# Attention values taken in blocks of 1024 columns, three of eight weight units by seven block products, in a one-core fp32 decoder layer

## The chip, the cores and the metric

The kernel runs on one core of a Trainium2 chip. Its time is the device time of one execution in microseconds (us), and a kernel is judged by the median of several executions. TensorE multiplies matrices, VectorE (DVE in the rows) and ScalarE (ACT) work on rows of 128 partitions, SyncE (SP) issues the weight transfers, and GpSimd (POOL) has no part in the work.

## The reference

One hybrid layer for 256 tokens of width 2048, in float32. One projection gives queries, keys and values of three dilated attention groups, two gate paths, the input of a pooling branch and two merging gates.

```python
h = jnp.einsum('bsd,de->bse', x, w_in)
q, k, v, z_attn, u_pool, z_pool, g_pre = jnp.split(h, idx, axis=-1)
# three groups (window, dilation) = (128,1), (512,4), (2048,16), eight heads of 128
o = sum over groups of softmax(lse)[g] * dilated_window_attention(q_g, k_g, v_g)
y_attn = o * silu(z_attn)
y_pool = causal_pool_mixer(u_pool, w_pool, pool_scale) * silu(z_pool)
g_attn, g_pool = sigmoid(g_pre + b_gate) split in two
merged = g_attn * (y_attn @ w_proj_attn) + g_pool * (y_pool @ w_proj_pool)
out = layer_norm(alpha * x + merged @ w_out, ln_gamma, ln_beta)
```

## The kernel before

Every float32 product is made of three matmuls: each operand is split into a high and a low part (w_hi and w_lo, xt's two halves), and high*high, high*low and low*high are added in PSUM (`product`, L493 to L495). Weights stream from memory in chunks of 128 x 2048 through a ring of three buffers. SyncE loads w_raw, ScalarE makes w_hi (L870, L976), VectorE makes w_lo = w_raw - w_hi (L1064, L1287), both in halves of 1024 columns and two chunks ahead of TensorE. ScalarE begins the next chunk when TensorE has finished the one two places before it, and a new load waits until w_lo of the chunk in its buffer is done.

The first part runs over eight heads, numbered 0 to 7. A head takes six chunks for the queries and keys of three groups. Each is a matmul with the weights standing and 512 token columns moving (L501) and a short one for the low part (L507). ScalarE then copies one half of the sum out of PSUM (corr, L885) and VectorE adds the other (L1078), which frees the bank; the semaphore `proj_free` counts these, and TensorE waits before chunk n+2 until chunk n is out (`next_bank`). Then come u_pool, z_pool and z_attn. Six of the eight heads (0, 1, 2, 4, 5, 6) also take four chunks of values: four tiles of 128 columns for all 256 tokens, eight products a chunk, so 24 value chunks and 192 products in all. Heads 3 and 7 take none.

After the queries and keys TensorE makes the scores. VectorE adds the mask and takes the maximum (`masked_max`, L1109 to L1126), ScalarE the exponential (L902), VectorE normalises (`normalise`, L1131, L1133), TensorE turns the probabilities (`turn_probs`, L589, L594), ScalarE and VectorE split them (pt, L917, L1171), and TensorE multiplies them with the values (`mix`, L630, L632). Between the steps TensorE works on the other chunks of the head. In a head with values the scores come after the first value chunk and the turning after the fourth. In heads 3 and 7 the scores stand inside the u_pool chunk, the turning behind z_pool, and the mixing behind z_attn. Both engines work in program order; on VectorE the pooling (`pool`, L1140 to L1152) stands between the normalising and the split of the probabilities.

After head 7, `pool_map` multiplies the pooled rows with their map, and then four gate blocks follow, one for each 1024 columns of the merging gates. A gate block takes eight pairs of weight tiles. A whole pair, "C", is eight products. A pair "S" is made by seven products of blocks with sums of weights and sums of tokens (Strassen's scheme in Winograd's form); it takes two places in the ring, a raw and a summed one (`seven_products`), and VectorE makes four sums of 512 columns in w_raw for it (L1297 to L1301) and splits 3584 weight columns in place of 2048. PATTERNS gives the order: one S in the first gate block, three in each of the others. The sums of tokens (x_sums) are made once, at the start of the first gate block (`make_combos`, L1263 to L1276). The projections and the output follow.

Of the kernel before, what the change touches and what calls it, by code (L numbers as in the profile page):

```python
# [27 lines left out]
P = 128  # L28
# [37 lines left out]
PATTERNS = ('CCCCCSCC', 'CCSCSCSC', 'CCSCSCSC', 'CCSCSCSC')  # L66
GATES = len(PATTERNS)
# [3 lines left out]
QK, V_GROUP, V_CHUNKS, V_TILES = 2 * GROUPS, 4, 4, 6  # L71
# [3 lines left out]
def groups_by(h):  # L75

    return -(-GROUPS * (h + 1) // V_GROUP)


def has_values(h):  # L80
    return groups_by(h) > groups_by(h - 1)


def a_chunks(h):
    return A_BANKED + V_CHUNKS * has_values(h)


def z_attn_at(h):

    return QK + V_CHUNKS if has_values(h) else QK + 2  # L90


def u_pool_at(h):
    return z_attn_at(h) + 1 if has_values(h) else QK


def z_pool_at(h):
    return u_pool_at(h) + 1

# [34 lines left out]
SCORES_AFTER, SOFTMAX_SUM = QK, QK + 1  # L134
VALUE_PARTS = [TT * sum(len(value_runs(g)) for g in range(before)) for before in range(groups_by(A_STEPS - 1) + 1)]
# [6 lines left out]
FIRST_TOGETHER, A_TOGETHER = 2, 1  # L142

# [17 lines left out]
def pairs_of(g):  # L161

    row, seven = PATTERNS[g], PAIRS - COMBINED
# [14 lines left out]

WHOLE, RAW, SUMS = range(3)


def b_items():

    kinds = {n: (WHOLE,) for n in range(CHUNKS)}
    for g in range(GATES):
        kinds.update({gate_chunk(g) + p: (RAW, SUMS) for p, (seven, _) in enumerate(pairs_of(g)) if seven})
    return [(kind, n) for n in range(CHUNKS) for kind in kinds[n]]


ITEMS = b_items()  # L190
# [9 lines left out]
def sevens_end(g):  # L200

    return max(ITEM[gate_chunk(g) + p] for p, (seven, _) in enumerate(pairs_of(g)) if seven) + 2


def layer_kernel(nc, first_d, x_d, stream_d, bias_d, scale_d, gamma_d, rows_d, row_kind_d, ident_d, mask_d,
                 coef_d, inv_d, beta_d, out_d):
    with ExitStack() as ctx:
# [42 lines left out]

        end_a, (q_hi, q_lo, keys, v_hi, v_lo, mask, s_sb, pt, mixed_corr, silu_za,
                qk_f, u_pad, pool_a, pool_b, inv) = place(at_phase, [
                    ("q_hi", [GROUPS, SEQ], F32R), ("q_lo", [GROUPS, SEQ], F32R),
                    ("keys", [GROUPS, 2, SEQ], F32R),
                    ("v_hi", [TT, V_TILES * P], F32R),
                    ("v_lo", [TT, V_TILES * P], F32R), ("mask", [TT, KEYS], F32),
                    ("s_sb", [TT, KEYS], F32), ("pt", [PT_BANKS, 2, 512], F32R),
                    ("mixed_corr", [SEQ], F32), ("silu_za", [SEQ], F32),
                    ("qk_f", [2, SEQ], F32), ("u_pad", [PAD + SEQ], F32), ("pool_a", [PAD + SEQ], F32),
                    ("pool_b", [PAD + SEQ], F32), ("inv", [POOL_TILES, PAD], F32)])  # L260

        _, (first_raw,) = place(at_ya + 2048, [("first_raw", [KT * PIECE_COLS], F32)])
        assert at_ya + 2048 + KT * PIECE_COLS * 4 <= at_phase
        _, (zeros,) = place(at_ya, [("zeros", [512], F32R)])

        end_b, (yp, merged) = place(at_phase + (base - at_phase) % LINE, [
            ("yp", [POOL_TILES, 2, SEQ], F32R), ("merged", [OT, 2, SEQ], F32R)])

        _, (yp_f,) = place(end_b - 2 * 2 * SEQ * 4, [("yp_f", [2, 2 * SEQ], F32)])


        _, (res,) = place(at_p, [("res", [TT, D_MODEL], F32)])
        _, (gate_rows,) = place(at_p, [("gate_rows", [2, 2, TT, BLOCK], F32)])
        at_merged = end_b - OT * 2 * SEQ * 4
        _, (x_f, s_f) = place(at_merged, [("x_f", [COMBINED * 2, SEQ], F32), ("s_f", [4, COMBINED, P], F32)])
        _, (x_sums,) = place(at_merged + OT * SEQ * 4, [("x_sums", [4, COMBINED, 2, P], F32R)])
        assert 4 * COMBINED * 2 * P * 4 <= OT * SEQ * 4 - 2 * 2 * SEQ * 4
        _, (gamma, rows) = place(at_ya, [("gamma", [D_MODEL], F32), ("rows", [D_MODEL], F32)])
        _, (rows_hi, rows_signed) = place(at_phase, [
# [6 lines left out]

        at_bias = at_szp + POOL_TILES * SEQ * 4
        _, (bias_rows,) = place(at_bias, [("bias_rows", [2, 2, BLOCK], F32)])
        assert at_bias + 4 * 2 * 2 * BLOCK <= at_phase
# [9 lines left out]
        v_ps = (attn_ps[:, 1536:1536 + V_GROUP * P], value_ps[:, 0:V_GROUP * P])  # L299
# [9 lines left out]
        def gate_sum(g, t, n):  # L309

            return (low_bank, high_bank)[g % 2](2 * n + t)

        def seven_sum(g, n):

            return (high_bank, low_bank)[g % 2](n)
# [44 lines left out]
        sums_ready = sem("sums_ready")  # L360
        sevens_added = sem("sevens_added")
# [86 lines left out]
        def landed(eng, n, j, i, per):  # L448

            eng.wait_ge(raw_landed[(n + j) % RING], 16 * ((n + j) // RING) + i * (16 * per // RING))  # L450
# [3 lines left out]
        def _(sp):  # L454
# [11 lines left out]
            whole = B_FIRST // RING  # L466
            with sp.Fori(1, whole) as i:
                for j in range(RING):

                    sp.wait_ge(lo_split, i * (2 * RING) + 2 * (j + 1))  # L470
                    sp.dma_start(w_raw[:, j, :],
                                 stream_d[bass.ds(i * RING + (RING + j), 1), :, :]
                                 .rearrange("a p n -> (a p) n")).then_inc(raw_landed[j], 16)
            for n in range(RING * (whole + 1), CHUNKS):
                sp.wait_ge(lo_split, 2 * ITEM[n - RING + 1])
                load(n % RING, n)
# [10 lines left out]
        def _(pe):  # L487
# [23 lines left out]
            def chunk(n, j, i, per, moving, together=A_TOGETHER, between=None):  # L511

                slot = (n + j) % RING
                for half in range(2):

                    count = 2 * (n + j) + half + 1 + i * (2 * per)
# [1104 lines left out]
```

## Time and profile before

| what | value |
|---|---|
| median of 3 executions | 933.92 us (933.55 to 934.13) |
| the profiled execution, its own time | 934.2 us |
| its span, first to last instruction | 932.4 us |
| mean granted TensorE clock | 0.998 of full speed |
| TensorE matmul | 925.3 us busy, 99% of the span |
| VectorE | 668.8 us, 72% |
| ScalarE | 418.6 us, 45% |
| weight loads on TensorE | 792.0 us, 85% |
| transfers | 180.78 MB, 194 GB/s on average |

A row of the busy column adds the time in which an instruction of the engine runs. Matmuls overlap, so their busy time counts the union, and the mean of one is longer than the distance from one start to the next. The chain of work that ended last lies on TensorE for 96% of the span.

### The profile page before, as it was taken

How to read it: one execution, taken by the hardware profiler on the slowest of the kernel's cores; microseconds unless marked ns; L12 is line 12 of the kernel's file. 1: busy time of each engine (PE TensorE's matmuls, PEld its weight loads, DVE VectorE, ACT ScalarE, POOL GpSimd, SP SyncE). 2: the span in 40 equal slices, each digit the busy share in tenths (PEclk: the TensorE clock that was granted, in tenths of full speed). 3: DMA queues.
4: the chain of work that ended last, by engine and by line, in shares of the span. 5: the costliest groups of instructions: out<-in, count | busy, mean ns of one | idle time of the engine just before them, and what ended most of it. 6: DMA issues, size and time to landing. Idle time of an engine off the chain costs nothing.

```text
span 932.4 us, 12108 instructions
## 1 busy us (share of the span) xinstructions
PE 925.3 (99%) x4808; PEld 792.0 (85%) x4808; DVE 668.8 (72%) x1004; ACT 418.6 (45%) x554; POOL 0.2 (0%) x4
## 2 busy tenths in 40 slices
PE   9999999999999999999999999999999999999997
PEld 7888888888888888888888888888888888888887
DVE  6767557765768657656765868898866998766866
ACT  6444345444444344444434434454634555434340
POOL 0000000000000000000000000000000000000000
PEclk9999999999999999999999999999999999999999
DMA  9744544645555543644645553565753556658432
GB/s 376 247 174 161 205 181 148 209 151 209 181 181 180 181 181 136 225 163 153 217 145 203 187 198 137 180 248 181 278 196 136 207 198 226 226 202 341 181 136 91
DMA packets 26857, 180.78 MB, mean 194 GB/s; under 512 B 3247, under 2 KB 3503, under 8 KB 6191
## 3 DMA queue, kind: packets, MB, share of 16 engines
q1 hardware_dynamic: 25776, 173.71, 51.7%
q10 hardware_dynamic: 1028, 6.33, 1.7%
q8 instruction: 38, 0.62, 0.3%
q14 instruction: 15, 0.12, 0.0%
HBM read 177.93 MB, written 2.10 MB: 193 GB/s over the span
## 4 chain that ended last, share of the span: by engine, by line
PE 96%; DVE 2%; ACT 1%; DMA 0%; issue 0%; DVEq 0%; ACTq 0%
PE proj_ps L501 27%; PE proj_ps L507 14%; PE attn_ps L493 8%; PE attn_ps L494 8%; PE attn_ps L495 8%; PE value_ps L495 4%; PE value_ps L493 4%; PE value_ps L494 4%; PE proj_ps L493 3%; PE proj_ps L495 3%; PE proj_ps L494 3%; PE mixed_ps L495 2%; PE mixed_ps L493 2%; PE mixed_ps L494 2%; PE mixed_ps L630 1%; PE proj_ps L544 1%
## 5 line engine op out<-in xcount | busy, mean ns | idle before, releaser
L501 PE MATMUL proj_ps<-xt,w_hi 128*128 128x512 f32 x1088 | 378.9, 393 | 0.0
L507 PE MATMUL proj_ps<-xt,w_lo 128*128 128x256 f32 x1088 | 302.1, 280 | 0.0
L501 PEld LDWEIGHTS proj_ps<-xt,w_hi 128*128 128x128 f32 x1088 | 202.6, 187 | 44.1
L1064 DVE TENSOR_TENSOR w_lo<-w_raw,w_hi 128x1024 fp32r<-128x1024 f32 x192 | 225.6, 1219 | 14.9 <-ACT w_hi L870 14.9
L976 ACT ACTIVATE w_hi<-w_raw 128x1024 fp32r<-128x1024 f32 (+1 forms) x142 | 139.2, 1023 | 154.7 <-PE mixed_ps L495 50.7
L507 PEld LDWEIGHTS proj_ps<-xt,w_lo 128*128 128x128 f32 x1088 | 205.6, 189 | 1.4
L870 ACT ACTIVATE w_hi<-w_raw 128x1024 fp32r<-128x1024 f32 x192 | 191.6, 1053 | 18.3 <-PE value_ps L495 18.1
L1287 DVE TENSOR_TENSOR w_lo<-w_raw,w_hi 128x1024 fp32r<-128x1024 f32 (+1 forms) x142 | 161.4, 1182 | 47.7 <-ACT w_hi L976 47.6
L885 ACT ACTIVATE corr<-proj_ps 128x256 f32<-128x256 f32 x70 | 26.9, 384 | 207.0 <-PE proj_ps L507 203.1
L494 PE MATMUL attn_ps<-w_lo,xt 128*128 128x512 f32 x192 | 74.8, 390 | 0.0
L493 PE MATMUL attn_ps<-w_hi,xt 128*128 128x512 f32 x192 | 74.8, 389 | 0.0
L495 PE MATMUL attn_ps<-w_hi,xt 128*128 128x512 f32 x192 | 74.8, 389 | 0.0
L1078 DVE TENSOR_TENSOR qk_f<-proj_ps,corr 128x256 f32<-128x256 f32 x46 | 19.5, 424 | 74.3 <-ACT corr L885 74.3
L495 PE MATMUL value_ps<-w_hi,xt 128*128 128x512 f32 x120 | 46.8, 390 | 0.0
L494 PE MATMUL value_ps<-w_lo,xt 128*128 128x512 f32 x120 | 46.7, 389 | 0.0
L493 PE MATMUL value_ps<-w_hi,xt 128*128 128x512 f32 x120 | 46.7, 389 | 0.0
L495 PEld LDWEIGHTS attn_ps<-w_hi,xt 128*128 128x128 f32 x192 | 36.0, 188 | 7.6
L493 PEld LDWEIGHTS attn_ps<-w_hi,xt 128*128 128x128 f32 x192 | 36.0, 188 | 7.2
L494 PEld LDWEIGHTS attn_ps<-w_lo,xt 128*128 128x128 f32 x192 | 36.1, 188 | 7.0
L902 ACT ACTIVATE s_sb<-s_sb,nmax 128x512 f32<-128x512 f32 x16 | 11.4, 715 | 44.7 <-DVE nmax L1126 44.7
L493 PEld LDWEIGHTS value_ps<-w_hi,xt 128*128 128x128 f32 x120 | 22.5, 188 | 4.8
L494 PEld LDWEIGHTS value_ps<-w_lo,xt 128*128 128x128 f32 x120 | 22.5, 188 | 4.7
(260 smaller groups left out, 1263.3 us busy)
## 6 DMA issues: line engine op xcount, KB each, us to landing
w_raw<-in_weights SPq DMA_DIRECT2D x158, 1024.0 KB, 4.8
first_raw<-in_first SPq DMA_DIRECT2D x8, 640.0 KB, 7.7
bias_rows<-in_gate_bias ACTq DMA_DIRECT2D x4, 512.0 KB, 4.2
res<-in_x_rows ACTq DMA_DIRECT2D x1, 2048.0 KB
out_rows<-res SPq DMA_DIRECT2D x8, 256.0 KB, 2.2
gamma<-in_gamma_row ACTq DMA_DIRECT2D x1, 1024.0 KB
beta<-in_beta_row ACTq DMA_DIRECT2D x1, 1024.0 KB
mask<-in_mask SPq DMA_DIRECT2D x1, 512.0 KB, 17.9
```

Source lines behind the costliest of these rows:

```text
L493: mm(out, a_hi, b_hi, start=first, stop=False)
L494: mm(out, a_hi, b_lo, start=False, stop=False)
L495: return mm(out, a_lo, b_hi, start=False, stop=last)
L501: mm(bank, w_hi[:, slot, k * P:(k + 1) * P], tile.rearrange("p a s -> p (a s)"), start=first, stop=False)
L507: done = mm(bank[:, SEQ:2 * SEQ], w_lo[:, slot, k * P:(k + 1) * P], tile[:, 0, :], start=False, stop=last)
L870: activation(w_hi[:, slot, cols], w_raw[:, slot, cols], ACT.Copy).then_inc(hi_split, 1)
L885: activation(corr[:, b, :], source, ACT.Copy).then_inc(act_evac, 1)
L902: activation(s_sb[:, t, :], s_sb[:, t, :], ACT.Exp, bias=nmax[:, t:t + 1], scale=SCALE, accum_out=den[:, t:t + 1]).then_inc(exp_done, 1)
L976: activation(w_hi[:, i % RING, cols], w_raw[:, n % RING, cols], ACT.Copy).then_inc(hi_split, 1)
L1064: tt(w_lo[:, slot, cols], w_raw[:, slot, cols], w_hi[:, slot, cols].bitcast(F32), ALU.subtract).then_inc(lo_split, 1)
L1078: tt(dst, source, corr[:, bank_of(n, j), :], ALU.add).then_inc(proj_free, 1)
L1287: tt(w_lo[:, i % RING, cols], w_raw[:, n % RING, cols], w_hi[:, i % RING, cols].bitcast(F32), ALU.subtract).then_inc(lo_split, 1)
```

## The change

The values are taken by heads 0, 2 and 5 alone, eight chunks each, as blocks of 1024 columns in the form of a gate block, with three S pairs of eight. The first gate block has two S pairs, now at the fourth and sixth place. S pairs in all: 20, where there were 10. All heads now have the order u_pool, z_pool, z_attn of heads 3 and 7, with the scores inside the u_pool chunk.

A value block fills all four banks of attn_ps and the four low banks. Its sums are put together in a buffer vt: ScalarE copies the first (`copy_first_seven`), VectorE adds four rows of 512 (`add_value_sevens`) and two of 1024 (`add_value_sums`), and ScalarE and VectorE split vt into v_hi and v_lo. The scores wait for these sums (`values_summed`), as they are written into the same banks. The sums of tokens are needed early, so `make_combos` stands in head 0 at its fourth chunk. y of each head and the pooled rows of heads 0 to 6 are kept in float32; y is split once at the start of the first gate block, the pooled rows once in head 7 (`p_hi_parts`, `p_lo_parts`). The loop in which SyncE issued the first loads is written out.

```diff
-PATTERNS = ('CCCCCSCC', 'CCSCSCSC', 'CCSCSCSC', 'CCSCSCSC')
-GATES = len(PATTERNS)
+V_HEADS = (0, 2, 5)
+VALUE_BLOCKS = len(V_HEADS)
+PATTERNS = ('CCSCSCSC', 'CCSCSCSC', 'CCSCSCSC', 'CCCSCSCC', 'CCSCSCSC', 'CCSCSCSC', 'CCSCSCSC')
+GATES = len(PATTERNS) - VALUE_BLOCKS
...
+            def value_products(h):
+                w = value_block(h)
+                pairs = pairs_of(w)
+                made = [pair for seven, pair in pairs if seven]
+                pe.wait_ge(pt_split, FROM + h * PT_BANKS)
+                for p, (seven, pair) in enumerate(pairs):
+                    if not seven:
+                        whole_pair(w, p, pair)
+                        continue
+                    if pair == made[0]:
+                        pe.wait_ge(combos_split, 1)
+                        pe.wait_ge(proj_free, FROM + h * A_BANKED + QK)
+                        pe.wait_ge(mixed_free, FROM + h)
+                    seven_products(w, p, pair, pair == made[0], pair == made[-1])
+                pe.wait_ge(values_copied, w + 1)
+                pe.wait_ge(sevens_added, 4 * (w + 1))
...
                 pe.wait_ge(pt_split, FROM + i * PT_BANKS)
+                if has_values(i):
+                    pe.wait_ge(values_summed, 2 * value_block(i) + 1)
...
+                    if first and j == COMBOS_AT:
+                        combo_hi_parts()
+                    if QK <= j < u_pool_at(i):
+                        continue
+                    if j == u_pool_at(i) and has_values(i):
+                        v_hi_parts(value_block(i))
+                    correction(n, own_bank=first and j in APART)
...
+            def p_lo_parts():
+                dve.wait_ge(p_hi_done, 1)
+                for tiles in (slice(0, POOL_TILES // 2), slice(POOL_TILES // 2, POOL_TILES - 1)):
+                    tt(p_lo[:, tiles, :], p_f[:, tiles, :], p_hi[:, tiles, :].bitcast(F32),
+                       ALU.subtract).then_inc(pool_split, 1)
...
+            def add_value_sevens(w):
+                e11, e21, e12, e22 = vt[:, 0, 0, :], vt[:, 0, 1, :], vt[:, 1, 0, :], vt[:, 1, 1, :]
+                dve.wait_ge(chunk_done, FROM + sevens_end(w))
+                dve.wait_ge(values_copied, w + 1)
+                tt(e12, seven_sum(1, 1), e11, ALU.add).then_inc(sevens_added, 1)
...
+            def add_value_sums(w):
+                dve.wait_ge(chunk_done, FROM + ITEM[wide_chunk(w) + PAIRS])
+                dve.wait_ge(sevens_added, 4 * (w + 1))
+                for n in range(2):
+                    at = vt[:, n, :, :].rearrange("p t c -> p (t c)")
+                    tt(at, attn_ps[:, n * 1024:(n + 1) * 1024], at, ALU.add).then_inc(values_summed, 1)
...
+                    if j == z_pool:
+                        freed(n - 1)
+                        pool(i)
+                    if j == u_pool and has_values(i):
+                        add_value_sums(value_block(i))
+                    for item in items_of(n):
+                        if has_values(i) and item == sevens_end(value_block(i)):
+                            add_value_sevens(value_block(i))
+                        if not first or j > 0:
+                            lo_parts(item + AHEAD)
+                    if first and j == COMBOS_AT:
+                        make_combos()
+                    if j == z_pool and i == A_STEPS - 1:
+                        p_lo_parts()
...
+                    if j == u_pool:
+                        if has_values(i):
+                            v_lo_parts(value_block(i))
+                        masked_max(i)
...
+                tt(tile_of(y_f, i), mixed_f[:, :], silu_za[:, :], ALU.mult).then_inc(y_ready, 1)
```

First place: VectorE in head 0, from the last value chunks on. Before, s_sb is the scores, w_lo the split of weights, v_lo the split of values and pt that of the turned probabilities; the rows begin at the end of the maximum.

```order
L1126 TENSOR_SCALAR nmax<-smax 128x2
L1131 RECIPROCAL rden<-den 128x2
L1133 TENSOR_SCALAR s_sb<-s_sb,rden 128x512 x2
L1064 TENSOR_TENSOR w_lo<-w_raw,w_hi 128x1024 x6
L1181 TENSOR_TENSOR v_lo<-attn_ps,v_hi 128x512
L1181 TENSOR_TENSOR v_lo<-value_ps,v_hi 128x512
L1171 TENSOR_TENSOR pt<-attn_ps,pt 128x512 x2
```

There the maximum and the normalising stand ahead of three chunks' splits and of the values. Now, on VectorE at the same place, vt is the buffer of the value sums:

```order
L1232 TENSOR_TENSOR w_lo<-w_raw,w_hi 128x1024 x6
L1253 TENSOR_TENSOR vt<-proj_ps,vt 128x512
L1255 TENSOR_TENSOR vt<-value_ps,vt 128x512
L1257 TENSOR_TENSOR vt<-mixed_ps,vt 128x512
L1258 TENSOR_TENSOR vt<-mixed_ps,vt 128x512
L1232 TENSOR_TENSOR w_lo<-w_raw,w_hi 128x1024 x2
L1266 TENSOR_TENSOR vt<-attn_ps,vt 128x1024 x2
L1232 TENSOR_TENSOR w_lo<-w_raw,w_hi 128x1024 x2
L1275 TENSOR_TENSOR v_lo<-vt,v_hi 128x2x512 x2
L1135 TENSOR_TENSOR s_sb<-attn_ps,mask 128x2x256
```

The value sums, the split of z_attn's weights and the split of the values now stand ahead of the maximum (the last row). The same rows stand in heads 2 and 5.

Second place: VectorE in head 0, from the split of chunk 5's weights on. Before, the sum that takes chunk 3 out of its bank follows at once:

```order
L1064 TENSOR_TENSOR w_lo<-w_raw,w_hi 128x1024 x2
L1078 TENSOR_TENSOR qk_f<-attn_ps,corr 128x256
L1203 CAST keys<-qk_f 128x256
L1204 TENSOR_TENSOR keys<-qk_f,keys 128x256
L1064 TENSOR_TENSOR w_lo<-w_raw,w_hi 128x1024 x2
```

Now, on VectorE at the same place, the sums of tokens (x_f and s_f) come in between:

```order
L1232 TENSOR_TENSOR w_lo<-w_raw,w_hi 128x1024 x2
L1208 TENSOR_TENSOR x_f<-xt 128x1536
L1211 TENSOR_TENSOR s_f<-x_f 128x384
L1212 TENSOR_TENSOR s_f<-x_f 128x384
L1214 TENSOR_TENSOR s_f<-s_f,x_f 128x384
L1216 TENSOR_TENSOR s_f<-x_f,s_f 128x384
L1104 TENSOR_TENSOR qk_f<-attn_ps,corr 128x256
```

Five additions moved ahead of the sum that frees chunk 3's bank. ScalarE now has, at this place, the high part of the sums (x_sums) ahead of the copy of chunk 3 (the second corr here):

```order
L910 ACTIVATE corr<-attn_ps 128x256
L903 ACTIVATE w_hi<-w_raw 128x1024 x2
L946 ACTIVATE x_sums<-s_f 128x12x128
L910 ACTIVATE corr<-attn_ps 128x256
L903 ACTIVATE w_hi<-w_raw 128x1024 x2
```

Before, that row of x_sums was not there, and the two corr rows had one chunk's w_hi between them.

Third place: VectorE in head 7, behind the pooling. Before:

```order
L1151 CAST p_hi<-sum_f 128x256
L1152 TENSOR_TENSOR p_lo<-sum_f,p_hi 128x256
L1064 TENSOR_TENSOR w_lo<-w_raw,w_hi 128x1024 x2
L1078 TENSOR_TENSOR gate_f<-proj_ps,corr 128x256
L1101 TENSOR_SCALAR gate<-th_gate 128x256
L1223 SCALAR_TENSOR_TENSOR szp<-gate_f,pool_scale,gate 128x256
L1171 TENSOR_TENSOR pt<-attn_ps,pt 128x512 x2
```

The split of the probabilities (pt) follows the gate. Now, on VectorE at the same place:

```order
L1181 CAST p_hi<-sum_f 128x256
L1182 TENSOR_TENSOR p_lo<-sum_f,p_hi 128x256
L1232 TENSOR_TENSOR w_lo<-w_raw,w_hi 128x1024 x2
L1188 TENSOR_TENSOR p_lo<-p_f,p_hi 128x1024
L1188 TENSOR_TENSOR p_lo<-p_f,p_hi 128x768
L1104 TENSOR_TENSOR gate_f<-proj_ps,corr 128x256
L1127 TENSOR_SCALAR th_gate<-th_gate 128x256
L1323 SCALAR_TENSOR_TENSOR szp<-gate_f,pool_scale,th_gate 128x256
```

The low parts of heads 0 to 6's pooled rows were added ahead of the gate and of pt.

## Rows read from the trace of the kernel before

**Rows 1.** The page, part 1: busy us and share of the span, TensorE's line
```profile
PE 925.3 (99%) x4808; PEld 792.0 (85%) x4808; DVE 668.8 (72%) x1004; ACT 418.6 (45%) x554; POOL 0.2 (0%) x4
```

**Rows 2.** Who waited for whom, TensorE: us in total, times, longest us; longest row
```profile
PE mixed_ps L639 <- DVE zeros L1083: 1.8, 1, 1.8
```

**Rows 3.** Groups by line and shape, TensorE: busy us, mean ns | idle us
```profile
L494 PE MATMUL attn_ps<-w_lo,xt 128*128 128x512 f32 x192 | 74.8, 390 | 0.0
```

**Rows 4.** Timeline, TensorE, first gate block: start us, us, what
```profile
579.09 0.40 PE L493 MATMUL value_ps<-w_hi,xt 128*128 128x512 f32 x1
...
599.27 0.39 PE L495 MATMUL mixed_ps<-w_hi,xt 128*128 128x512 f32 x1
599.81 0.50 PE L493 MATMUL proj_ps<-w_hi,xt 128*128 128x512 f32 x1 [0.15 <-DVE w_lo L1287]
```

**Rows 5.** Timeline, VectorE and ScalarE, end of the second gate block
```profile
653.65 4.63 DVE L1287 TENSOR_TENSOR w_lo<-w_raw,w_hi 128x1024 fp32r<-128x1024 f32 x4 [1.09 <-ACT w_hi L976]
...
659.52 0.69 DVE L1316 TENSOR_TENSOR gate_rows<-proj_ps,gate_rows 128x512 f32<-128x512 f32 x1
660.13 0.68 DVE L1318 TENSOR_TENSOR gate_rows<-mixed_ps,bias_rows 128x512 f32<-128x512 f32 x1
...
662.76 2.01 ACT L976 ACTIVATE w_hi<-w_raw 128x1024 fp32r<-128x1024 f32 x2 [3.43 <-PE attn_ps L495]
```

**Rows 6.** Timeline, ScalarE's first row and VectorE, head 3
```profile
268.51 0.38 ACT L885 ACTIVATE corr<-proj_ps 128x256 f32<-128x256 f32 x1 [3.27 <-PE proj_ps L507]
272.92 0.69 DVE L1109 TENSOR_TENSOR s_sb<-attn_ps,mask 128x512 f32<-128x512 f32 x1 [0.51 <-PE attn_ps L495]
...
278.52 0.48 DVE L1140 SCALAR_TENSOR_TENSOR pool_a<-u_pad,coef 128x256 f32<-128x256 f32 x1
...
281.40 0.29 DVE L1151 CAST p_hi<-sum_f 128x256 fp32r<-128x256 f32 x1
...
282.07 2.35 DVE L1064 TENSOR_TENSOR w_lo<-w_raw,w_hi 128x1024 fp32r<-128x1024 f32 x2
...
286.03 1.28 DVE L1171 TENSOR_TENSOR pt<-attn_ps,pt 128x512 fp32r<-128x512 f32 x2
```

**Rows 7.** Timeline, TensorE, head 3: turning and mixing
```profile
281.05 0.60 PE L589 MATMUL attn_ps<-ident,s_sb 128*128 128x128 f32 x4
...
287.48 0.41 PE L630 MATMUL mixed_ps<-pt,v_hi 128*128 128x512 f32 x1
```

**Rows 8.** Timeline, VectorE, head 0: from the maximum to behind the normalising
```profile
47.65 0.69 DVE L1109 TENSOR_TENSOR s_sb<-attn_ps,mask 128x512 f32<-128x512 f32 x1 [3.19 <-PE attn_ps L495]
...
52.83 4.63 DVE L1064 TENSOR_TENSOR w_lo<-w_raw,w_hi 128x1024 fp32r<-128x1024 f32 x4
```

**Rows 9.** Timeline, VectorE and ScalarE, head 0, chunks 3 and 4
```profile
31.71 0.42 DVE L1078 TENSOR_TENSOR qk_f<-attn_ps,corr 128x256 f32<-128x256 f32 x1
...
34.99 0.38 ACT L885 ACTIVATE corr<-proj_ps 128x256 f32<-128x256 f32 x1 [2.98 <-PE proj_ps L507]
```

**Rows 10.** Timeline, VectorE and ScalarE, sums of tokens at the first gate block
```profile
582.24 1.75 DVE L1263 TENSOR_TENSOR x_f<-xt 128x1536 f32<-128x1536 f32 x1
...
585.55 0.56 DVE L1271 TENSOR_TENSOR s_f<-x_f,s_f 128x384 f32<-128x384 f32 x1
586.15 1.49 ACT L963 ACTIVATE x_sums<-s_f 128x1536 fp32r<-128x1536 f32 x1 [5.91 <-DVE s_f L1271]
587.54 1.99 ACT L976 ACTIVATE w_hi<-w_raw 128x1024 fp32r<-128x1024 f32 x2
```

**Rows 11.** Timeline, VectorE and TensorE, end of head 7
```profile
568.71 1.28 DVE L1171 TENSOR_TENSOR pt<-attn_ps,pt 128x512 fp32r<-128x512 f32 x2
...
570.25 0.36 PE L493 MATMUL attn_ps<-p_hi,w_hi 128*128 128x256 f32 x1
```

**Rows 12.** TensorE's first matmuls (timeline), and the last stretch (windows; PEclk before DMA share)
```profile
1.82 3.78 PE L639 MATMUL mixed_ps<-zeros 128*128 128x512 f32 x8 [1.82 <-DVE zeros L1083]
...
930.00:932.40 2.40, 0.00 (x0) 0.00 (x0) 0.00 (x0) 0.00 (x0) 0.00 (x0) 0.50 0.60 228
```

More of the change, by code:

```diff
@@ L132 @@
 FROM = 1
-SCORES_AFTER, SOFTMAX_SUM = QK, QK + 1
-VALUE_PARTS = [TT * sum(len(value_runs(g)) for g in range(before)) for before in range(groups_by(A_STEPS - 1) + 1)]
+VALUE_PARTS = [sum(len(value_runs(m)) for m in range(2 * blocks)) for blocks in range(VALUE_BLOCKS + 1)]
 KEYS = SEQ + (GROUPS - 1) * P
@@ L273, in layer_kernel @@
[L273 to L278, printed above, removed]
@@ L296, in layer_kernel, with merged_tiles @@
         mixed_ps = psum("mixed_ps", [P, 512])
-        v_ps = (attn_ps[:, 1536:1536 + V_GROUP * P], value_ps[:, 0:V_GROUP * P])
+        def merged_tiles(first, count):
+            half, at = (merged_a, merged_b)[first // (OT // 2)], first % (OT // 2)
+            return half[:, at:at + count, :, :]
         def low_bank(n):
@@ L465, in _ @@
                 sp.dma_start(dst, src).then_inc(consts_landed, 16)
[L466 to L474, printed above, removed]
+            for n in range(2 * RING, CHUNKS):
                 sp.wait_ge(lo_split, 2 * ITEM[n - RING + 1])
@@ new lines, in whole_pair @@
+            def whole_pair(w, p, pair):
+                i, side = ITEM[wide_chunk(w) + p], side_of(w)
+                for a in range(2):
+                    pe.wait_ge(lo_split, 2 * i + a + 1)
+                    for n in range(2):
+                        if w == wide_of(0) and p == 0 and a == 0 and n == 1:
+                            pe.wait_ge(mixed_free, FROM + A_STEPS)
+                        for t in range(TT):
+                            done = product(wide_sum(side, t, n), *activations(2 * pair + a, t),
+                                           *weights(i, (1 - n, 2 + n)[a]),
+                                           p == 0 and a == 0, p == PAIRS - 1 and a == 1)
+                done.then_inc(chunk_done, 1)
@@ L1227, in gated_mix @@
-            def gated_mix(i):
-                dve.wait_ge(mixed_corr_done, i + 1)
-                tt(mixed_f[:, :], mixed_ps[:, 0:SEQ], mixed_corr[:, :], ALU.add).then_inc(mixed_free, 1)
-                dve.wait_ge(mixed_free, FROM + i + 1)
-                chain.link(tt(mixed_f[:, :], mixed_f[:, :], silu_za[:, :], ALU.mult))
-                split(mixed_f[:, :], ya, i, y_split)
-            for i in range(A_STEPS - 1):
-                head(i, i == 0)
-                gated_mix(i)
-            head(A_STEPS - 1, False)
@@ new lines, in gated_mix @@
+            def gated_mix(i):
+                dve.wait_ge(mixed_corr_done, i + 1)
+                tt(mixed_f[:, :], mixed_ps[:, 0:SEQ], mixed_corr[:, :], ALU.add).then_inc(mixed_free, 1)
+                dve.wait_ge(mixed_free, FROM + i + 1)
+                tt(tile_of(y_f, i), mixed_f[:, :], silu_za[:, :], ALU.mult).then_inc(y_ready, 1)
+            for i in range(A_STEPS - 1):
+                head(i, i == 0)
+                gated_mix(i)
+            head(A_STEPS - 1, False)
+            lo_parts(ITEM[POOL_MAP] + AHEAD)
```

582 lines of the change are left out of this document (288 added, 294 removed).

## The prediction, made before the changed kernel was run

> **What bounds the kernel now.** I read the busy line of the page first: TensorE is busy 925.3 us, VectorE 668.8, ScalarE 418.6 [rows 1]. Then the list of who waited for whom: TensorE's longest wait is 1.8 us, ahead of its first matmul [rows 2]; the others add up to 1 us. So the kernel lasts as long as TensorE's instructions take, and the time changes in two ways only: fewer matmuls, or new waits.
>
> What is a matmul worth? The group of 128x512 matmuls has a mean of 390 ns [rows 3], but the timeline shows the next one starting long before that: from 579.09 to 599.27 there are 89 steps of one matmul, 0.227 us each [rows 4]. The next start is at 599.81, where 599.50 was due: a wait of 0.3 us for VectorE, the only one inside the work that I count.
>
> The second step was to see how near VectorE is to being waited for. In head 3, which has the order that all heads now get, the split of the probabilities ends at 286.03 + 1.28 = 287.31 and the mixing starts at 287.48 [rows 6, 7]: 0.17 us to spare. At the end of head 7 it ends at 568.71 + 1.28 = 569.99, and pool_map, which overwrites the banks, starts at 570.25 [rows 11]: 0.26 us. These places decide.
>
> **The change part by part.**
>
> *Fewer products.* Ten more S pairs save a product of three matmuls each: 30 x 0.227 = **-6.8 us**. The value products themselves stay 192 less these. By the mean of 390 ns it would be 11.7 us [rows 3]. The Trainium skill ("Perfetto Trace Analysis", Identifying the Most-Contended Engine) warns that matmul busy time is a bad measure since matmuls are pipelined; by that rule too the distance of starts counts, and the trace agrees: 0.227 against 0.390. With the mean the sum below would end at 932.1.
>
> *S pairs in the value blocks.* Their order is that of the second gate block, where VectorE still had 1.09 us idle before a split [rows 5] and TensorE did not wait. I take 0; the bound is 1 us a block if ScalarE's other work gets in the way.
>
> *The token sums in head 0.* Five additions now stand between the split of chunk 5's weights and the sum that frees chunk 3's bank. That sum started at 31.71 [rows 9]. From the first addition to the end of the last it took 585.55 + 0.56 - 582.24 = 3.87 us [rows 10], so they end at 35.58. ScalarE then makes x_sums, 0.04 us later, and goes on after 587.54 - 586.15 = 1.39 us [rows 10]: its copy of chunk 3, which is queued behind, runs from 37.01 to 37.39 (0.38 us as in rows 9), and VectorE's sum of 0.42 ends at 37.81. TensorE may start chunk 5 only then. Chunk 4 was seen ended at 34.99 [rows 9], so 2.8 us are lost at least, and with the moment a signal takes I count **+3.0**. Bounds 2.8 and 3.3. Where the sums stood before, the first gate block, their cover is discussed below.
>
> *The softmax in heads 0, 2 and 5.* I count from the moment at which ScalarE sees the end of the chunk before u_pool: 268.51 in head 3 [rows 6], and 662.76 at the end of the second gate block [rows 5], which stands for the end of a value block. An operation of 1024 columns on VectorE takes (4.63 - 2.35) / 2 = 1.14 us [rows 5, 6], one of 512 takes 0.61 to 0.69 [rows 5].
> In the gate block four splits begin at -9.11 and are over at -4.55. Then come, in a value block: four vt additions (2.6, to -1.95), z_pool's split (2.28, to 0.33), two vt sums of 1024 (2.28, to 2.61), z_attn's split (to 4.89), two splits of values (to 7.17). Only then does the maximum start. In head 3 it started at 4.41. It is 2.76 late.
> In head 0, where nothing else held it, the maximum, the exponential and the normalising took 52.83 - 47.65 = 5.18 us [rows 8]; so pooling starts at 12.35. In head 3 it started at 10.01: 2.34 late. The pooling ends in one copy in place of a cast and a subtraction (0.67 us between 281.40 and 282.07, [rows 6]); I take half of it off. The split of next weights, the gate and the probabilities' split are then 2.00 late and end at 18.80 + 2.00 = 20.80. The mixing could start at 18.97 [rows 7]: a wait of 1.83, and three heads make **+5.5**.
> The turning, at 12.54 [rows 7], gets its probabilities at about 12.45 and hardly waits. The scores, half a chunk into u_pool, find the vt sums done. Behind TensorE's wait stand the rest of the heads' chunks; VectorE catches up there, as a query or key chunk costs it less than TensorE. The operations on vt have no row before: if they cost nothing, the wait is 0; if each is as dear as the longest of these widths (0.69 and 1.22), it is 0.7 more than 1.83. I take the middle, since reading attn_ps cost 0.69 for 512 columns as well [rows 6].
> Heads 1, 3, 4 and 6 have head 3's order and a shorter pooling: 0.
>
> *The pooled rows in head 7.* Splits of 1024 and 768 columns stand ahead of the gate and the probabilities' split: 1.75 x 1.14 = 2.0 us. That split ends at 571.99 in place of 569.99, and pool_map waits from 570.25: **+1.75**. Head 7 keeps its own cast and subtraction, so nothing is given back. Bounds 1.4 and 2.2.
>
> *y split once, and the first gate block.* VectorE loses the token sums there (3.87 and the split of their low part) and gets one split of 2048 columns (2.3), which waits for ScalarE's high part. So it is at least 1.5 us earlier, and the wait of 0.3 [rows 4] should go: **-0.3**. But the first S pair comes at the fourth place and adds a raw split and four sums to it. Laid out with the same prices, its second part is ready about 0.2 us before TensorE wants it, an estimate. Bounds 0 and +1.
>
> *SyncE's loop written out* changes no order of loads: 0.
>
> **Sum**, against the profiled execution's own 934.2: -6.8 - 0.3 + 3.0 + 5.5 + 1.75 = +3.15, so 937.35; the median before is 0.3 lower than that execution, which gives **937.1**.
>
> **The rivals.**
>
> *The mixing does not wait (not slower).* Place: the probabilities' split in heads 0, 2, 5; price 5.5 us, which gives 931.6. For it: the rows on vt are priced from neighbours, and ScalarE might hand over sooner. Against it: every split behind them is measured, and VectorE had only 0.17 us to spare. It decides where the maximum is 0.93 us late or less (0.42 is caught up at the copy that held the exponential in head 3, 0.34 in pooling, 0.17 is spare); the kernel breaks even at 1.05 us less wait a head, a maximum 1.7 us late.
>
> *All new waits are hidden*: only the count of matmuls acts: 933.9 - 7.1 = 926.8. For it: TensorE waited nowhere before. Against it: three places at which a sum of rows overruns.
>
> *Head 0's wait is hidden*: 934.1, no change. Against it: the order has the additions ahead of the freeing sum.
>
> *The clock falls.* In the last stretch, with TensorE idle, the granted clock is 0.50 [rows 12], that is 1.2 GHz. The first eight matmuls, after an idle start, took 3.78 us, 0.47 each [rows 12], against 0.227: 2 us more for eight. If the 3 us wait in head 0 lets the clock fall, one such episode gives 939.1; if the mixing waits do so too, up to 947. Against it: the other waits are short, and the mean granted clock of the whole execution is 0.998. The Trainium skill ("TensorE: Matmul & The Clock Gate", The HAM clock gate) says that the throttled state is the default and activity releases it, so that an idle array goes back to half clock; the end of this trace agrees.
>
> **How the numbers follow.** Chances: the forecast 0.55, with an own range of 935.8 to 938.8; no wait at the mixing 0.17 (930.5 to 933.5); all hidden 0.08; head 0's wait hidden 0.07; the clock 0.13 (938.8 to 942). A measurement of this kernel can tell about 0.2%, 1.9 us. Slower by more than that: 0.53 of the forecast and the 0.13 of the clock, 0.66. Faster: the 0.08, and 0.10 of the second case, 0.18. Within: 0.16. The range leaves out most of the 0.08 and the ends of the clock's case and of the second: 931.0 to 940.0.
>
> **What would show it.** TensorE's matmul count falls by 30. In the list of waits: one of about 3 us on the sum in head 0 (`proj_free`), three of about 1.8 us at the mixing with VectorE's pt as the releaser, one of 1.7 at pool_map with the same releaser, none of 0.3 in the first gate block. Outside these stages all stretches have the same length. VectorE's maximum in heads 0, 2 and 5 starts some 7 us after the value block, not 4.4. The forecast is wrong if the mixing waits are under 1 us, if TensorE waits inside the S pairs or for the turning, or if its clock is under 1 anywhere before the end.

## The result, and the profile after

The changed kernel takes 941.58 us (median of 4, 941.09 to 942.27), the kernel before 933.82 in the same comparison: ratio 1.0086, 95% interval [1.0073, 1.0098]. It is slower, as forecast, but by 7.8 us in place of 3.2, and outside the range. The profiled execution took 941.7 (span 939.8), against 934.2 before: +7.5.

The page of the kernel after, part 1, answers to [rows 1]; the other fence is the list of who waited for whom, TensorE (us in total, times, longest), and answers to [rows 2]:

```profile
PE 923.6 (98%) x4778; PEld 788.0 (84%) x4778; DVE 720.6 (77%) x1053; ACT 439.7 (47%) x570; POOL 0.2 (0%) x4
```

```profile
PE mixed_ps L634 <- issue: 4.6, 3, 1.6
PE proj_ps L518 <- DVE qk_f L1104: 2.9, 1, 2.9
PE mixed_ps L643 <- DVE zeros L1109: 1.8, 1, 1.8
PE attn_ps L510 <- DVE pt L1202: 1.7, 1, 1.7
```

There are 30 matmuls fewer, and every wait of the forecast is there: three at the mixing, one in head 0, one at pool_map. The wait of 0.3 us in the first gate block [rows 4] is gone.

**Head 0** answers to [rows 9, 10]. From the timeline of the kernel after (VectorE, ScalarE, TensorE; start us, duration):

```profile
31.60 1.75 DVE L1208 TENSOR_TENSOR x_f<-xt 128x1536 f32<-128x1536 f32 x1
...
34.91 0.56 DVE L1216 TENSOR_TENSOR s_f<-x_f,s_f 128x384 f32<-128x384 f32 x1
37.29 0.42 DVE L1104 TENSOR_TENSOR qk_f<-attn_ps,corr 128x256 f32<-128x256 f32 x1 [1.82 <-ACT corr L910]
35.51 1.48 ACT L946 ACTIVATE x_sums<-s_f 128x1536 fp32r<-128x1536 f32 x1 [7.98 <-DVE s_f L1216]
36.90 0.36 ACT L910 ACTIVATE corr<-attn_ps 128x256 f32<-128x256 f32 x1
37.77 0.74 PE L518 MATMUL proj_ps<-xt,w_hi 128*128 128x512 f32 x2 [2.94 <-DVE qk_f L1104]
...
45.01 0.40 PE L510 MATMUL attn_ps<-w_hi,xt 128*128 128x512 f32 x1
```

The chain is the one priced: five sums, x_sums, the copy, the freeing sum, 2.94 us of wait. But chunk 5, from 37.77 to the value block at 45.01, lasts 7.24 us, and a chunk of 16 pairs elsewhere 5.55. The windows of the kernel after say why (PEclk is the number ahead of the last two):

```profile
38.00:40.00 2.00, 2.00 (x9) 1.71 (x9) 1.97 (x4) 2.00 (x4) 0.00 (x0) 0.60 0.00 0
40.00:42.00 2.00, 2.00 (x8) 1.66 (x8) 2.00 (x2) 1.32 (x2) 0.00 (x0) 0.54 0.20 33
42.00:44.00 2.00, 2.00 (x13) 1.78 (x12) 1.93 (x5) 0.00 (x0) 0.00 (x0) 1.00 0.88 319
```

Behind the wait TensorE had its lower clock, 1.2 GHz, for most of 38 to 42 us: 7.24 - 5.55 = 1.7 us more.

**The softmax of head 0** answers to [rows 5 to 8]. The first row is ScalarE's, which saw the value block's end at 86.78; the second is the maximum, the third the split of the probabilities, the fourth the mixing:

```profile
86.78 2.01 ACT L903 ACTIVATE w_hi<-w_raw 128x1024 fp32r<-128x1024 f32 x2 [3.01 <-PE attn_ps L512]
...
93.94 0.69 DVE L1135 TENSOR_TENSOR s_sb<-attn_ps,mask 128x512 f32<-128x512 f32 x1
...
106.23 1.28 DVE L1202 TENSOR_TENSOR pt<-attn_ps,pt 128x512 fp32r<-128x512 f32 x2
107.61 0.47 PE L634 MATMUL mixed_ps<-pt,v_hi 128*128 128x512 f32 x1 [1.56 <-issue]
```

From 86.78 the maximum starts 7.16 later (forecast 7.17) and the split ends 20.73 later (forecast 20.80). "Issue" as the releaser hides that the mixing starts 0.10 us behind VectorE's pt. From the start of the last pair to that of the mixing it takes 2.00 to 2.09 us in place of 0.35: the three mixings lose 1.7 us each, 5.1 in all. For pool_map that step is 2.24 us, against 0.45 before: 1.8 lost.

**What else is longer.** A query or key chunk is 16 pairs of matmuls, one of 512 columns and one of 256. Two stretches of two chunk starts each, from TensorE's timeline of the kernel after:

```profile
109.31 0.39 PE L518 MATMUL proj_ps<-xt,w_hi 128*128 128x512 f32 x1
...
114.96 0.40 PE L518 MATMUL proj_ps<-xt,w_hi 128*128 128x512 f32 x1
...
317.50 0.39 PE L518 MATMUL proj_ps<-xt,w_hi 128*128 128x512 f32 x1
...
323.05 0.39 PE L518 MATMUL proj_ps<-xt,w_hi 128*128 128x512 f32 x1
```

The first chunk takes 5.65 us, the second 5.55: 0.353 us a pair against 0.347, with the granted clock at 1.00 in both. The pace changes only where other matmuls come in between (value block, scores, turning, mixing) and then holds to the next such place. Counted from the first value block to the end of head 7, as (mean step - 0.3467) times the pairs of each stretch, the kernel after loses 4.5 us by it (702 pairs at 0.353), the kernel before 1.3 (186 pairs, half of them behind the mixing of head 3). The rest of the document calls this sum the excess; where a stretch is taken to begin and end moves it by some 0.3 us.

So the 7.5 us of the profiled execution are: -7.1 for the matmuls and the wait in the gate block, +2.9 and +1.7 in head 0, +5.1 at the mixings, +1.8 at pool_map, +3.2 of pace, which makes 7.6.

### The profile page after: what moved, and what is told of

The parts are those of the page before. It is cut to its first block, busy times and chain, and to the rows that moved or that the text cites. A ratio compares the mean times of both kernels' runs of the same rounds, so it can differ in the third digit from the quotient of the medians.

```text
span 939.8 us, 11790 instructions
## 1 busy us (share of the span) xinstructions
PE 923.6 (98%) x4778; PEld 788.0 (84%) x4778; DVE 720.6 (77%) x1053; ACT 439.7 (47%) x570; POOL 0.2 (0%) x4
## 4 chain that ended last, share of the span: by engine, by line
PE 95%; DVE 3%; issue 1%; DMA 0%; ACT 0%; DVEq 0%; ACTq 0%
PE proj_ps L518 26%; PE proj_ps L524 13%; PE attn_ps L510 9%; PE attn_ps L512 9%; PE attn_ps L511 9%; PE proj_ps L510 4%; PE proj_ps L512 4%; PE proj_ps L511 4%; PE mixed_ps L512 2%; PE mixed_ps L510 2%; PE mixed_ps L511 2%; PE value_ps L512 2%; PE value_ps L510 2%; PE value_ps L511 2%; PE mixed_ps L634 1%; DVE w_lo L1232 1%
## 5 line engine op out<-in xcount | busy, mean ns | idle before, releaser
L1232 DVE TENSOR_TENSOR w_lo<-w_raw,w_hi 128x1024 fp32r<-128x1024 f32 (+1 forms) x354 | 405.5, 1190 | 63.0 <-ACT w_hi L903 62.7
L903 ACT ACTIVATE w_hi<-w_raw 128x1024 fp32r<-128x1024 f32 (+1 forms) x354 | 347.8, 1029 | 214.3 <-PE attn_ps L512 76.8
L511 PE MATMUL attn_ps<-w_lo,xt 128*128 128x512 f32 x235 | 91.5, 389 | 0.0
L510 PE MATMUL attn_ps<-w_hi,xt 128*128 128x512 f32 x235 | 91.4, 389 | 0.0
L512 PE MATMUL attn_ps<-w_hi,xt 128*128 128x512 f32 x235 | 91.4, 389 | 0.0
L512 PEld LDWEIGHTS attn_ps<-w_hi,xt 128*128 128x128 f32 x235 | 44.1, 188 | 9.2
L510 PEld LDWEIGHTS attn_ps<-w_hi,xt 128*128 128x128 f32 x235 | 44.1, 188 | 9.1
L510 PE MATMUL proj_ps<-w_hi,xt 128*128 128x512 f32 x69 | 26.9, 391 | 0.0
L511 PE MATMUL proj_ps<-w_lo,xt 128*128 128x512 f32 x69 | 26.9, 389 | 0.0
L512 PE MATMUL proj_ps<-w_hi,xt 128*128 128x512 f32 x69 | 26.9, 389 | 0.0
L510 PE MATMUL proj_ps<-w_hi,ya 128*128 128x512 f32 x64 | 25.1, 392 | 0.0
L512 PE MATMUL proj_ps<-w_hi,ya 128*128 128x512 f32 x64 | 24.9, 389 | 0.0
L511 PE MATMUL proj_ps<-w_lo,ya 128*128 128x512 f32 x64 | 24.9, 389 | 0.0
L634 PE MATMUL mixed_ps<-pt,v_hi 128*128 128x256 f32 (+1 forms) x48 | 13.5, 358 | 4.6 <-issue 4.6
```

What stands on the lines that cost most here:

```text
L510: mm(out, a_hi, b_hi, start=first, stop=False)
L511: mm(out, a_hi, b_lo, start=False, stop=False)
L512: return mm(out, a_lo, b_hi, start=False, stop=last)
L634: mm(out[:, :, queries], v_hi[:, kt, v], pt[:, bank, :, cols], start=(g, kt) == tiles[0], stop=False)
L903: activation(w_hi[:, i % RING, cols], w_raw[:, n % RING, cols], ACT.Copy).then_inc(hi_split, 1)
L1232: tt(w_lo[:, i % RING, cols], w_raw[:, n % RING, cols], w_hi[:, i % RING, cols].bitcast(F32), ALU.subtract).then_inc(lo_split, 1)
```

## The experiments

Eleven kernels, each timed against the kernel before on the same chip (its median was 933.4 to 933.6 there). The open questions were whether the lower clock came from the stop, and where the pace came from. Theory at the start: both follow TensorE's waits.

**The token sums out of the way.** x_f goes behind chunk 3's freeing sum, the four other sums to chunk 4, x_sums behind ScalarE's copy of chunk 4, the low part to chunk 5 (combo_rows makes x_f, make_combos the sums of s_f; the lines added first stand ahead of the chunk's lo_parts, combo_rows behind its qk_split).

```diff
-                    if first and j == COMBOS_AT:
-                        make_combos()
-                    if first and j == COMBOS_AT + 1:
-                        combo_lo_parts()
+                    if first and j == COMBOS_AT + 1:
+                        make_combos()
+                    if first and j == COMBOS_AT + 2:
+                        combo_lo_parts()
...
+                    if first and j == COMBOS_AT:
+                        combo_rows()
```

> The changed kernel (941.58) with the token sums of head 0 spread over chunks 3, 4 and 5, each behind the sum that frees a bank. Theory (the 2.94 us wait before chunk 5 brought TensorE to half pace for the chunk's first 3 us): the wait goes, the granted clock stays 1.00 from 38 to 42 us and the chunk takes 5.55 us in place of 7.24, so -2.9 - 1.7 = -4.6: 937.0. Rival (the slow start of chunk 5 has another cause, such as weights that land late): only the wait goes, -2.9: 938.7, and the clock in the records still falls somewhere in head 0.

Measured: 936.12 (933.74 to 938.01, 9 runs), ratio 1.0028 [1.0017, 1.0038]. No wait in head 0. The starts of chunk 5 and of the value block, and the clock, windows of this kernel:

```profile
33.81 0.62 PE L518 MATMUL proj_ps<-xt,w_hi 128*128 128x512 f32 x2
...
39.39 0.40 PE L510 MATMUL attn_ps<-w_hi,xt 128*128 128x512 f32 x1
```

```profile
38.00:40.00 2.00, 2.00 (x13) 1.73 (x12) 1.93 (x5) 1.65 (x4) 0.00 (x0) 1.00 0.45 74
40.00:42.00 2.00, 2.00 (x11) 1.65 (x10) 2.00 (x3) 1.44 (x2) 0.00 (x0) 1.00 1.01 422
```

Chunk 5 lasts 5.58 us and the clock stays at 1.00: without the stop there is no lower clock. The median falls by 5.5 us, which alone does not tell the 4.6 of the theory from 2.9, as runs of this kernel differ by 4 us among themselves. The profiled execution, 933.74, is the fastest of the nine: besides the wait and the clock (2.9 and 1.7), its work ahead of chunk 5 is 1.0 us shorter (33.81 against 37.77 - 2.94), and its excess is some 2 us smaller.

**Pooling later.** In heads 0, 2 and 5 it goes behind the split of the probabilities.

```diff
-                    if j == z_pool:
-                        freed(n - 1)
+                    if j == z_pool + has_values(i):
+                        freed(n - 1 - has_values(i))
                         pool(i)
```

> The changed kernel with pooling moved behind the split of the probabilities in heads 0, 2 and 5; memory layout and TensorE's program unchanged. All theories: the three mixing waits (5.1 us by starts) go. Theory (a wait ahead of the mixing leaves the query and key chunks behind it at 0.353 us a pair in place of 0.347): the chunks after these mixings run at 0.347, another 2.5 to 2.9 us: 933.7. Rival (memory layout or the seven-product value blocks set the pace of the pairs): they stay at 0.353, only -5.1: 936.5.

Measured: 934.62 (931.66 to 935.85, 10 runs), ratio 1.0008 [0.9998, 1.0017]. The three waits are gone and the time is 7.0 us less, of which the waits are 5.1. But the theory of pace falls: without a wait the pairs behind the mixings of heads 2 and 5 still go at 0.353, those of head 0 at 0.347; excess 3.6 us. In the kernel with the sums spread it was the reverse: behind mixings that did wait, heads 0 and 5 ran at 0.347.

**The split of pooled rows earlier.** In head 7 it goes between the maximum and u_pad. ScalarE's half of the split moves ahead of its copy of u_pool, and waits there for the scores; the diff shows VectorE's half.

```diff
-                    if j == z_pool and i == A_STEPS - 1:
-                        p_lo_parts()
...
                         masked_max(i)
+                        if i == A_STEPS - 1:
+                            p_lo_parts()
```

> The changed kernel with the split of the pooled rows moved into the softmax of head 7, between the maximum and u_pad, where VectorE waits for the exponential. Expected by all theories: pool_map's wait of 1.7 us falls to 0.1 to 0.5, so -1.4 to -1.7: about 940.0. Rival (pool_map waits for its own split of pooled rows or its weights, not for the probabilities): no change, 941.6.

Measured: 939.35 (937.29 to 940.87, 4 runs), ratio 1.0054 [1.0036, 1.0072]. pool_map's wait is no longer in the list; 2.2 us less, with 1.7 expected and the scatter larger than the difference.

**All three**, with no line beyond those above.

> All three moves together. Theory with both the clock and the pace of pairs: -4.6 - 5.1 - 2.7 - 1.6 = -14.0: 927.6, faster than before (933.82) by 6.2. If the pace of pairs stays slow: 930.3. If neither clock nor pace were tied to the waits: -2.9 - 5.1 - 1.6: 932.0.

Measured: 928.61 (927.96 to 929.54), ratio 0.995 [0.9932, 0.9968]: faster than before, and between the two readings of the pace (927.6 and 930.3). No wait of the changed stages is left, and the excess is still 3.5 us, so the slow pace needs no wait.

**The tiles' place.** What else differs between the kernels in head 3, where the order of work is the same? The diff also lays out the on-chip memory anew. Before, the attention tiles (queries, keys, values, scores, probabilities) stood 416 bytes behind a 512-byte line (the small tiles ahead of them take 1440 bytes); after, they stand on lines. Lines are counted from the first tile of the program; its own address is not on record.

```diff
-        at_ya = at + (base - at) % LINE
-        skew = LINE - (at_ya - at)
...
-        at_szp = at + skew
...
+        at_y = at + (base - at) % LINE
```

Three kernels move them, and with them the buffers of VectorE and ScalarE that lie behind. The changed kernel, and the one with all three moves, get 416 bytes (and 512 more behind, to make room):

```diff
+        at_q += 416
...
+        at_yp += 512
```

The kernel before loses them; there the gate and copy buffers ahead of the attention tiles move too:

```diff
-        skew = LINE - (at_ya - at)
+        skew = 0
```

> The changed kernel (941.58) with the attention tiles (queries, keys, values, scores, probabilities) 416 bytes further on, which is their offset from a 512-byte line in the kernel before; order of work unchanged. Every wait stays. Theory (the change moved these tiles onto 512-byte lines, and by their place the reading of operands during scores, turning and mixing leaves the query and key pairs behind at 0.353 us or 0.347): the pairs after the scores run at 0.347 as in head 3 of the kernel before, the excess over 0.3467 us a pair falls from 4.5 us to some 1.5, and the time to about 938.5. Rival (the order of work on TensorE sets the pace, above all the seven-product value blocks, or chance does): the pairs after the scores stay at 0.353, 941 to 942.

> The kernel before (933.82) with its attention tiles on 512-byte lines, as the change has them, and nothing else. Theory of the tiles' place: the pairs after the scores in heads 3 and 7 fall to 0.353, some more stretches after the mixing do too, and the time becomes 934.5 to 936.5 and scatters by 2 us or more from run to run as that of the changed kernel. Rival (the order of work): no change, 933.3 to 934.1.

> The kernel with all three moves (928.6), and the attention tiles 416 bytes further on. Theory of the tiles' place: the excess of the pairs falls from 3.5 us to about 1, so 926 and less scatter. Rival: 928.6 as without.

Measured: the kernel before on lines takes 937.28 (936.93 to 937.5), ratio 1.0039 [1.0025, 1.0053]. Nothing but addresses differs, and it is 3.9 us slower: excess 4.7 us in place of 1.3. The theory had forecast 936.5 at most, and the expected scatter did not come. The chunk behind head 0's mixing, first the kernel before, then the same on lines:

```profile
71.94 0.40 PE L501 MATMUL proj_ps<-xt,w_hi 128*128 128x512 f32 x1
...
77.50 0.39 PE L501 MATMUL proj_ps<-xt,w_hi 128*128 128x512 f32 x1
```

```profile
71.61 0.40 PE L501 MATMUL proj_ps<-xt,w_hi 128*128 128x512 f32 x1
...
77.26 0.40 PE L501 MATMUL proj_ps<-xt,w_hi 128*128 128x512 f32 x1
```

All three moves with the offset: 925.61 (925.41 to 926.28), ratio 0.9916 [0.99, 0.9933], excess 0.7 us; 3.0 less than on lines, and the fastest of all. What the place does is plainest at the scores of head 4: the start of the chunk before them, half a chunk, the scores (keys), the chunk behind them and the next. First the changed kernel, on lines, then all three moves, off them:

```profile
345.23 0.39 PE L518 MATMUL proj_ps<-xt,w_hi 128*128 128x512 f32 x1
...
350.78 0.39 PE L518 MATMUL proj_ps<-xt,w_hi 128*128 128x512 f32 x1
...
353.55 0.28 PE L591 MATMUL attn_ps<-keys,q_hi 128*128 128x256 f32 x1
...
355.18 0.40 PE L518 MATMUL proj_ps<-xt,w_hi 128*128 128x512 f32 x1
...
360.83 0.40 PE L518 MATMUL proj_ps<-xt,w_hi 128*128 128x512 f32 x1
```

```profile
333.69 0.39 PE L520 MATMUL proj_ps<-xt,w_hi 128*128 128x512 f32 x1
...
339.23 0.39 PE L520 MATMUL proj_ps<-xt,w_hi 128*128 128x512 f32 x1
...
342.01 0.28 PE L593 MATMUL attn_ps<-keys,q_hi 128*128 128x256 f32 x1
...
343.64 0.40 PE L520 MATMUL proj_ps<-xt,w_hi 128*128 128x512 f32 x1
...
349.20 0.39 PE L520 MATMUL proj_ps<-xt,w_hi 128*128 128x512 f32 x1
```

Both come in at 5.55 us a chunk; the one on lines leaves at 5.65, the other at 5.56.

The changed kernel with the offset took 940.84 (940.56 to 941.42), ratio 1.0077 [1.006, 1.0094], and 938.5 was expected. Its excess did fall, from 4.5 to 2.6 us. In the profiled execution another fall of the clock took most of that gain: pool_map's start, and the windows behind it, in this kernel:

```profile
576.71 0.41 PE L512 MATMUL attn_ps<-p_hi,w_hi 128*128 128x256 f32 x1 [1.82 <-DVE pt L1204]
```

```profile
576.00:578.00 2.00, 1.29 (x7) 1.32 (x8) 2.00 (x3) 1.65 (x3) 0.00 (x0) 0.72 0.00 0
578.00:580.00 2.00, 2.00 (x11) 2.00 (x11) 1.46 (x3) 0.74 (x2) 0.00 (x0) 0.50 0.22 33
```

A wait of 1.73 us at the same place left the clock at 1.00 in the profiled execution of the changed kernel:

```profile
578.66 0.36 PE L510 MATMUL attn_ps<-p_hi,w_hi 128*128 128x256 f32 x1 [1.73 <-DVE pt L1202]
```

```profile
578.00:580.00 2.00, 1.34 (x11) 1.37 (x12) 2.00 (x3) 1.60 (x3) 0.00 (x0) 1.00 0.00 0
```

pool_map to the end lasts 939.3 - 576.71 = 362.6 us here and 939.8 - 578.66 = 361.1 there. The other three executions, 940.56 to 941.42, were not profiled, so why none of them came near 938.5 is not shown. Nor does the place alone bring the fast pace here: behind the mixings of heads 2 and 5, which still wait, the pairs go at 0.353 at this offset too.

**A stop alone, in the kernel before.** Five operations on scratch that nothing reads hold VectorE ahead of chunk 3's freeing sum.

```diff
+                    if first and j == 3:
+                        busy = szp[:, 0:4, :]
+                        chain.link(nc.vector.memset(busy, 0.0))
+                        for _ in range(4):
+                            chain.link(tt(busy, busy, busy, ALU.add))
```

> The kernel before (933.82) with one clearing and four dependent additions of 1024 columns put ahead of the sum that frees chunk 3's bank in head 0, on scratch that nothing reads: some 5.3 us of VectorE's time, and by that a stop of TensorE of 2.5 to 3.5 us ahead of chunk 5, and nothing of the change. Theory (the stop itself brings the half clock): the granted clock falls behind the stop, chunk 5 lasts over 7 us, and the kernel becomes slower by the stop and another 1.7 us: about 938.5 for a stop of 3.0. Rival (the half clock came with something else of the change, such as the token sums' traffic): only the stop, about 936.8, clock 1.00.

Measured: 939.42 (939.13 to 939.79), ratio 1.0063 [1.0046, 1.008]. Chunk 5's start, that of the value chunk behind it, and the windows of this kernel:

```profile
38.04 0.80 PE L501 MATMUL proj_ps<-xt,w_hi 128*128 128x512 f32 x1 [3.48 <-DVE qk_f L1078]
...
45.23 0.40 PE L493 MATMUL attn_ps<-w_hi,xt 128*128 128x512 f32 x1
```

```profile
38.00:40.00 2.00, 1.96 (x6) 1.67 (x7) 1.94 (x4) 1.98 (x2) 0.00 (x0) 0.50 0.00 0
40.00:42.00 2.00, 2.00 (x10) 1.72 (x9) 1.93 (x4) 0.02 (x1) 0.00 (x0) 0.67 0.00 0
42.00:44.00 2.00, 2.00 (x13) 1.78 (x12) 2.00 (x3) 0.00 (x0) 0.00 (x0) 1.00 0.83 274
```

The stop is 3.48 us, the chunk lasts 45.23 - 38.04 = 7.19, so 1.64 too long: 5.1 us together. The medians differ by 6.0, the two profiled executions by 4.9 (939.13 and 934.2). The stop alone brings the lower clock; none of the change is needed. What makes up the rest between the medians is not shown.

The Trainium skill ("TensorE: Matmul & The Clock Gate", Part 1: The HAM clock gate) has the throttled clock as the default, which activity lifts. The traces agree: 0.50 to 0.67 in the windows from 38 to 42 us behind stops of 2.94 and 3.48 us, and 1.00 at the same place where the stop was taken away.

**Which offset, and which tiles.** The kernel with all three moves, once more, with 32 and with 256 bytes, and with 416 bytes for values, scores, probabilities and what lies behind them, without queries and keys.

The first line is one kernel, with 256 in its place another; the second is the third, in which queries and keys (up to at_v) stay on lines.

```diff
+        at_q += 32
...
+        at_s, (v_hi, v_lo) = place(at_v + 416, [
```

> The kernel with all three moves, the attention tiles 32 bytes behind a 512-byte line in place of 416 (925.6) or 0 (928.6). If any step off the line is enough: pairs at 0.347 after most scores and mixings, excess about 0.7 us, 925.6. If the exact offset matters: excess 3 us or more, 928 to 929.

> The same with an offset of 256 bytes. If any step off a 512-byte line is enough: 925.6, excess about 0.7 us. If only an offset that is not a multiple of 64 bytes helps, as 416 and 32 are not: no help, 928.6, excess 3 us or more.

> The kernel with all three moves, queries and keys left on 512-byte lines, only values, scores and probabilities 416 bytes further on. If the tiles that the scores read (queries, keys) set the pace behind the scores, and those that turning and mixing read set it behind these: the pairs stay at 0.353 behind all scores (8 x 1.5 chunks at 0.105 us, 1.2 us) and run at 0.347 behind the mixing: excess about 1.3 to 1.5 us, 926.3. If it is the queries and keys alone: 928.6. If it is the others alone: 925.6.

Measured, beside the two from above:

| offset of the attention tiles | median us | ratio | excess, us |
|---|---|---|---|
| 0 | 928.61 (927.96 to 929.54) | 0.995 [0.9932, 0.9968] | 3.5 |
| 256 | 928.52 (926.83 to 930.81) | 0.9946 [0.9927, 0.9966] | 4.3 |
| 416, queries and keys 0 | 926.94 (926.21 to 927.55) | 0.9926 [0.9909, 0.9942] | 2.2 |
| 32 | 927.14 (925.44 to 928.06) | 0.9928 [0.9912, 0.9945] | 1.7 |
| 416 | 925.61 (925.41 to 926.28) | 0.9916 [0.99, 0.9933] | 0.7 |

256 does not help and 32 does, in part. With queries and keys at 0 or 256 the pairs that follow a scores stage directly run at 0.353 in every profiled execution; with 32 or 416 they keep the pace at which they came in. That part is settled for these four offsets; what rule stands behind them they do not tell. Behind the turning and the mixing the pace goes either way, even at the same head. That is so mostly in kernels on lines, but also off them: at 0.353 behind head 3's mixing in the kernel before, and behind head 2's with 32 bytes. What decides there stays open; so does what in the hardware makes the step of 6 ns a pair.

## Why the prediction was wrong

- *Fewer products*, -6.8, and the gate block's -0.3: right. 30 matmuls less, that wait gone; the kernel with all moves and the old offset is 7.8 us faster than before, where "all hidden" gave 7.1.
- *S pairs in the value blocks*, 0: right, no wait inside them.
- *Token sums in head 0*, +3.0: the wait was 2.94. *The softmax*, +5.5: 5.1. *The pooled rows*, +1.75: 1.8. The rivals without these waits fell.
- *The clock* failed. The sum gave it nothing, and it cost 1.7 us. It stood among the rivals with a chance of 0.13 and 2 us for an episode, so the size was nearly known. That rival's range, 938.8 to 942, holds the result, but by luck: the one episode that came gives it 939.1 at most, and the rest is the pace below. A clock under 1 before the end was also one of the prediction's own signs of being wrong. The argument against it was the mean granted clock of an execution in which TensorE stops nowhere for long: such a mean says nothing of a stop that the change brings. The stop in the kernel before shows it alone. The wider form of this rival (the mixing waits too) did not come in the profiled execution, the clock being 1.00 there; pool_map's wait did it in one kernel, the changed one with the offset.
- *"Outside these stages all stretches have the same length"* failed, by 3.2 us. The prediction has no term for the tiles' place, though the diff moves them. The kernel before with nothing but that move became 3.9 us slower, and with all three moves the way back gave 3.0. In the changed kernel itself the way back took 1.9 us off the excess of 4.5; the 1.3 that are left above the kernel before have no shown cause. The trace of before held a hint, which was not looked for: behind head 3's mixing [rows 7] its pairs ran at 0.353 for six chunks.

With both, the forecast of +3.15 becomes 3.15 + 1.7 + 3.2 = 8.05, against 7.5 in the profiled execution and 7.8 in the medians.

## What to carry to other kernels

Price a new stop of TensorE with the slower matmuls that may follow it, not with its length alone. The profile's first matmuls, before the clock has risen, gave nearly the size here: 2 us, and 1.7 came. A change of layout is a change: compare the offsets of the tiles that TensorE reads, before and after, and take a run that moves nothing else. Where long stretches differ by two per cent at full clock, look for the places at which the pace switches, and not for a wait.

## What the runs showed of the hardware that was not expected

- Pairs of 512 and 256 columns have two paces, 0.347 and 0.353 us, that hold for up to 48 us (the kernel before on lines, behind head 2's mixing) and switch only where other matmuls come in between. They don't follow memory traffic. Three windows of the changed kernel, the first two at 0.353 and the third at 0.347 (the DMA share is the number before the last):

```profile
115.00:120.00 5.00, 5.00 (x31) 4.34 (x30) 3.42 (x5) 2.28 (x3) 0.00 (x0) 1.00 0.59 213
305.00:310.00 5.00, 5.00 (x32) 4.39 (x31) 3.92 (x12) 3.04 (x7) 0.00 (x0) 1.00 0.00 0
320.00:325.00 5.00, 5.00 (x30) 4.40 (x29) 3.40 (x6) 2.20 (x4) 0.00 (x0) 1.00 0.64 223
```

  The Trainium skill ("SBUF — State Buffer", SBUF: two separate sides) says that TensorE's reads wait for no DMA and no other engine; these rows agree, as the slow pace came with and without transfers, and the fast one with them.
- The offset of queries and keys within a 512-byte line sets the pace behind the scores: 0 and 256 give 0.353, 32 and 416 leave it as it was. For the kernel before the line cost 3.9 us, 0.4%.
- The stop of 2.93 to 2.95 us ahead of chunk 5 brought the lower clock in all four profiled executions that have it. pool_map's stop brought it where it lasted 1.82 us (0.50) and left it at 1.00 in three other kernels, where it lasted 1.71 to 1.73.
